# Second expert matrices loaded from ScalarE's own hardware queue instead of SyncE's

## The diff under test

SyncE keeps all first matrices and, in quarters, w2(30) and w2(31); it also still loads w2(0). w2(1) to w2(29) are issued by ScalarE, both halves at once, after it has copied y of the expert before out of PSUM. SyncE's order is now w1 alone, each half as soon as its slot is read.

```diff
-            def reload_w2(i, e):
-
-                sp.wait_ge(w2_used, i)
-                load_w2(e, 0)
-                sp.wait_ge(y_done, i)
-                load_w2(e, 1)
...
                 with sp.Fori(0, (CAUGHT_UP - 1) // 2) as pair:
                     e = 2 * pair + 1
-                    reload_w2(i0 + e, e)
                     reload_w1(i0 + e + 3, e + 3, 0)
-                    reload_w2(i0 + e + 1, e + 1)
                     reload_w1(i0 + e + 4, e + 4, 1)
-                reload_w2(i0 + CAUGHT_UP, CAUGHT_UP)
                 x = CAUGHT_UP + 3
                 sp.wait_ge(w1_used, 3 * (i0 + x) - 4)
                 load_w1(x, 0, 0)
-                reload_w2(i0 + CAUGHT_UP + 1, CAUGHT_UP + 1)
                 sp.wait_ge(h_ready[1], i0 + x - 1)
                 load_w1(x, 0, 1)
                 with sp.Fori(0, (EXPERTS - 4 - CAUGHT_UP - 3) // 2) as pair:
                     e = 2 * pair + CAUGHT_UP + 2
-                    reload_w2(i0 + e, e)
                     reload_w1(i0 + e + 2, e + 2, 1)
-                    reload_w2(i0 + e + 1, e + 1)
                     reload_w1(i0 + e + 3, e + 3, 0)
                 for x, slot, landed in ((EXPERTS - 3, 1, w1_later_in), (EXPERTS - 2, 0, w1_late_in), (EXPERTS - 1, 1, w1_last_in)):
-                    reload_w2(i0 + x - 2, x - 2)
                     for q in range(4):
...
+            def load_w2(e):
+
+                for j in range(W2_LOADS):
+                    rows = slice(j * W2_ROWS * P, (j + 1) * W2_ROWS * P)
+                    eng.dma_start(w2[:, j * W2_ROWS:(j + 1) * W2_ROWS, :],
+                                  w_exp_out[0, e, rows, :].rearrange("(p b) n -> p b n", b=W2_ROWS)).then_inc(w2_in[j], 16)
+
             def one_round(r):
...
                 read_y(i0)
-                with eng.Fori(1, EXPERTS - 2) as e:
+                load_w2(1)
+                with eng.Fori(1, EXPERTS - 3) as e:
                     i = i0 + e
                     read_cab(i)
                     read_actT(i)
                     sigmoid(i + 1)
                     read_y(i)
+                    load_w2(e + 1)
+                i = i0 + EXPERTS - 3
+                read_cab(i)
+                read_actT(i)
+                sigmoid(i + 1)
+                read_y(i)
                 i = i0 + EXPERTS - 2
```

## The computation

```python
def expert_block(args):
    tok_b, gate_b, e = args
    xb = x_pad[tok_b]
    h = xb @ w1[e] + b1[e]              # w1[e]: 1024 x 2048
    y = clamped_swiglu(h) @ w2[e] + b2[e]   # w2[e]: 1024 x 1024
    return y * gate_b[:, None].astype(y.dtype)
```

## Baseline

| | before |
|---|---|
| median time | 1084.34 us |
| profiled execution: time, span | 1082.32 us, 1080.2 us |
| PE busy | 1026.9 us (95%) |
| ACT busy | 121.4 us (11%) |
| DVE busy | 223.1 us (21%) |
| HBM traffic over the span | 395 GB/s |
| share of SyncE's queue q1 | 93.2% of 16 engines |
| share of ScalarE's queue q10 | 0.0% |
| TensorE idle before L898 (first layer), put down to w1 loads | 25.3 us |
| TensorE idle before L973 (second layer), put down to w2 loads | 10.2 us |

### Profiler output for the unedited kernel

How to read it: one execution, slowest core, us unless ns; L and a number is a source line. 1 busy time by engine, 2 the same in 40 slices (tenths; PEclk the granted TensorE clock), 3 DMA queues, 4 the chain that set the end, 5 groups by cost and what they waited for, 6 DMA issues and landing times.

```text
span 1080.2 us, 14156 instructions
## 1 busy us (share of the span) xinstructions
PE 1026.9 (95%) x6013; PEld 430.7 (40%) x6013; DVE 223.1 (21%) x536; ACT 121.4 (11%) x231; POOL 12.9 (1%) x25
## 2 busy tenths in 40 slices
PE   9999999999999999999999999999999999999995
PEld 7865554333333333333333333333333333333331
DVE  3354343111111111111111111111111111111111
ACT  1123141000000000000000000000000000000011
POOL 0120000000000000000000000000000000000000
PEclk9999999999999999999999999999999999999998
DMA  9942697999999999999999999999999999999994
GB/s 347 377 121 116 274 408 308 386 431 431 433 431 431 428 430 436 428 407 422 431 434 433 428 427 430 431 430 430 431 431 428 439 432 427 428 427 427 428 422 184
DMA packets 33320, 427.33 MB, mean 396 GB/s; under 512 B 5392, under 2 KB 5840, under 8 KB 15024
## 3 DMA queue, kind: packets, MB, share of 16 engines
q1 hardware_dynamic: 32512, 425.19, 93.2%
q0 software_dynamic: 624, 1.73, 0.6%
q10 hardware_dynamic: 160, 0.07, 0.0%
HBM read 425.90 MB, written 1.05 MB: 395 GB/s over the span
## 4 chain that ended last, share of the span: by engine, by line
PE 62%; DMA 35%; DVE 1%; issue 1%; SPq 1%; ACT 0%; DVEq 0%
PE psum L898 25%; DMA ring<-in_w_exp_in 23%; PE psum L973 14%; DMA ring<-in_w_exp_out 12%; PE psum L618 5%; PE psum L613 4%; PE psum L877 3%; PE psum L868 3%; PE psum L759 3%; PE psum L938 1%; PE psum L918 1%; PE psum L946 1%; PE psum L604 1%; DMA g_rows<-in_norm_ffn_g 0%; PE psum L957 0%
## 5 line engine op out<-in xcount | busy, mean ns | idle before, releaser
L898 PE MATMUL psum<-ring,state 128*64 128x512 f32 x2048 | 488.2, 609 | 27.2 <-DMA ring<-in_w_exp_in 25.3
L898 PEld LDWEIGHTS psum<-ring,state 128*64 128x64 f32 x2048 | 139.2, 138 | 279.1 <-issue 251.5
L973 PE MATMUL psum<-ring,state 128*64 128x512 f32 x1024 | 227.1, 593 | 10.2 <-DMA ring<-in_w_exp_out 10.2
L1503 DVE TENSOR_TENSOR state<-psum,g_perm 128x512 f32<-128x512 f32 x32 | 22.1, 691 | 628.0 <-PE psum L868 628.0
L1052 ACT ACTIVATE state<-psum 128x512 f32<-128x512 f32 (+1 forms) x104 | 55.0, 529 | 792.7 <-PE psum L938 297.5
L973 PEld LDWEIGHTS psum<-ring,state 128*64 128x64 f32 x1024 | 72.0, 137 | 153.6 <-issue 132.5
L877 PE MATMUL psum<-state 64*128 64x512 f32 x256 | 63.6, 615 | 0.7 <-ACT state L1052 0.7
L868 PEld LDWEIGHTS psum<-sel,state 128*128 128x128 bf16 x1536 | 53.8, 118 | 26.1 <-issue 25.1
L868 PE MATMUL psum<-sel,state 128*128 128x64 bf16 x1536 | 57.4, 198 | 0.7 <-DVE sel L1497 0.4
L618 PE MATMUL psum<-ring 128*128 128x256 f32 x256 | 56.2, 380 | 0.5 <-DVE ring L1264 0.5
L618 PEld LDWEIGHTS psum<-ring 128*128 128x128 f32 x256 | 48.3, 190 | 7.9 <-issue 0.9
(11 more groups left out here) (201 smaller groups left out, 342.9 us busy)
## 6 DMA issues: line engine op xcount, KB each, us to landing
ring<-in_w_exp_in SPq DMA_DIRECT2D x56, 4096.0 KB, 28.0
ring<-in_w_exp_out SPq DMA_DIRECT2D x60, 2048.0 KB, 20.1
ring<-in_w_exp_in SPq DMA_DIRECT2D x15, 2048.0 KB, 30.8
ring<-in_w_in SPq DMA_DIRECT2D x6, 2048.0 KB, 16.1
ring<-in_w_exp_out SPq DMA_DIRECT2D x8, 1024.0 KB, 26.4
ring<-in_w_out SPq DMA_DIRECT2D x2, 2048.0 KB, 11.5
ring<-in_w_in SPq DMA_DIRECT2D x4, 512.0 KB, 6.9
ring<-in_w_exp_in SPq DMA_DIRECT2D x2, 1024.0 KB, 6.1
```

Of the source, the lines that this page charges most:

```text
L898: ins = mm(psum[half * 64:half * 64 + 64, H0 + n, :], xT[:, slot, k, :], w1[slot][:, k, cols], start=(k == 0), stop=(k == KC - 1))
L973: ins = mm(psum[half * 64:half * 64 + 64, at, :], lhs, weights[:, k, half * NW:(half + 1) * NW], start=False, stop=(k == KC - 1))
L1503: v.tensor_tensor(xT[:, buf, :, :], psum[:, TURNED, :].rearrange("p (k s) -> p k s", k=KC), g_perm[:, :].rearrange("p (k a) -> p k a", a=1 ...
```

## Timing with the edit

The edit cost 2.6% of the run time.

The changed kernel took 1111.84 us (median of 4 runs, 1107.98 to 1115.44), the kernel before 1083.49 us beside it (median of 4): a ratio of 1.0263, interval 1.0243 to 1.0283. It is 28 us slower.

What follows compares the result with a forecast made beforehand. The prediction took the weights' transfer to bound the experts, with nothing to gain; TensorE's remaining work would come about 17 us later at the end: 1084.3 + 17 = 1101 us, range 1084 to 1112.

Steps and rivals of the forecast that it cites:

- The kernel is bound by the transfer and nothing is to be gained: Experts' loop: 29.2 us each is 12.58 MB at 430 GB/s; no byte goes away or can come sooner.
- w1 gets two thirds where both queues are full: Experts' loop: engines alternate packets, w1 has 32 KB rows; w2 takes 29 us, its loop 37 us instead of 29.2.
- w1 runs ahead until its queue is dry part of the time, and the loop is back at the transfer's pace: Experts' loop: TensorE falls behind, then the loop returns to 29.2 us with the transfer full, TensorE staying behind the bytes.
- The price is paid at the end, about 17 us: Last experts: w1(31) lands before second layer 29, the queue then idles; TensorE's remaining work comes about 17 us later.
- 19.5 us of w1(31), less 2 us of waits: Kernel's end: w1(31), 8.39 MB or 19.5 us, lands early; some 2 us of TensorE's waits go; about 17 us lost.
- Sharing by bytes would cost only some 4 us: Experts' loop, other case: w2 lands in 19.5 us, inside the 21.6 us allowed; only some 4 us lost.
- Two queues move 1% more: Weights' transfer, rival: about 1% over 430 GB/s with w2 in time, over 850 us gives 1076 us; faster had chance 0.14.

## Looking back

### Why the prediction was right, and where its sum fell short

The main cause: with both queues full, the DMA engines take one row of each in turn, and w1's rows are twice as long as w2's. So w1 gets about two thirds of the bytes and lands before it is needed, and w2, which is needed first, lands late. TensorE falls behind the bytes and is still behind when they run out: after the change it worked 17 us past the end of the weights' transfer, before it 4 us. With w1's rows halved to 16 KB, and nothing else changed, the changed kernel took 1089.5 us instead of 1111.8.

- *The kernel is bound by the transfer and nothing is to be gained.* Right. From 200 to 1040 us the DMA share was 1.00 before and after, and no version with two queues was faster than the kernel before.
- *w1 gets two thirds where both queues are full.* Right. With w1's issue held back so that both matrices start together, 81 rows of each moved in 10 us, 2.65 MB against 1.33, the loop of w2 took 37.8 us (37 forecast), and the kernel 1242 us.
- *w1 runs ahead until its queue is dry part of the time, and the loop is back at the transfer's pace.* Right. In one load of w2 (issued at 620 us) the trace has w1 at 1.15 of 1.36 MB from 620.5 to 624 us, no w1 at all from 628 to 632, and w1 again at 1.05 of 1.74 MB from 632 to 636, after its next half was issued at 629.1. Waits for w1 vanished, those for w2 rose from 10.2 to 53.1 us.
- *The price is paid at the end, about 17 us.* The mechanism was right, the size was off: it is 28 us, and 1111.8 us lies at the very edge of the range of 1084 to 1112. The term "19.5 us of w1(31), less 2 us of waits" took for granted that the transfer keeps its pace and that w1(31), the last first matrix, lands just as second layer 29 begins. Second layer 29, which has to run before w2(30) can be issued, in fact began 31.0 us later than before (1051.9 against 1020.8 us). Before, w1(31) landed 23.6 us after that layer began (1044.4 less 1020.8). After, it landed at 1045.9 us, 1.5 us later by the clock, and 6.0 us before the layer began. 23.6, 1.5 and 6.0 make the 31 us that stand in place of the 19.5. From the start of that layer to the end of the last one it took 42.2 us instead of 45.7, so 3.5 us were gained there (2.8 of them waits) and not 2, which leaves 27.5 us of the profiled span.
- *Sharing by bytes would cost only some 4 us.* Tested with equal rows: with w1 in 16 KB rows w2 got half of the bytes (3.47 against 3.39 MB in 16 us), and the kernel lost 6.9 us, 5.1 of which the kernel before also loses with such rows (1087.8 against 1082.7 us).
- *Two queues move 1% more.* They moved less, 426 against 429 GB/s.

The second queue as such is not the cause. With all loads on one queue, but w1 ahead of w2, the kernel took 1098.3 against 1082.7 us, so the order alone costs 15.6 us. Nor is the late issue of w2 the main part: with its first half issued in the middle of the second layer, as before the change, the kernel took 1102.5 us.

The traces say where each version pays. The first column is how much later than in the kernel before the weights' transfer ended (at full share), the second how much longer than its 4.1 us TensorE worked behind that, to the end of the last second layer; both in us, from the profiled executions.

| version | transfer ends later | TensorE behind it |
|---|---|---|
| one queue, w1 ahead of w2 | 2.0 | 14.0 |
| the changed kernel | 14.6 | 12.9 |
| the changed kernel, w2's first half issued earlier | 10.0 | 12.6 |
| the changed kernel, w1 in 16 KB rows | 2.4 | 4.9 |

TensorE's lag costs 13 to 14 us in each of the first three, where w1 runs ahead. The 12 us between the order alone on one queue and the changed kernel are all in the end of the transfer: some 7 us of it is the hole near the end (8.8 us against 1.5), and the rest, about 5 us, the slower transfer. With w2's first half issued earlier the hole is nearly gone (0.35 us), the slower transfer is not (424 GB/s up to 1040 us).

What stays open is why the transfer was slower: 426 GB/s from 200 to 1040 us in the changed kernel against 430 on one queue with w1 first. Two queues alone do not show it: with 16 KB rows two queues moved 428 GB/s and one queue 427. Open is also what the longer second layers (250.9 against 232.3 us of TensorE in all, at a granted clock of 0.972 against 0.996) add to the lag and to the hole, as no run took them away by themselves.

### What to carry to other kernels

A kernel that is bound by its transfers has one thing left to lose, the order of the bytes, and one queue in the order of need keeps it for nothing. Two queues gave it away here: each got a share by the size of its rows, not by what was needed next. So before moving a stream to its own queue, compare row sizes and ask how long its buffer's loop (load, use, issue) may take. A DMA share of 1.00 doesn't show such a loss; it shows in which matrix the waits are on, and in how long TensorE still works when the last weights are in (17 us instead of 4).

### What the runs showed of the hardware

- Two full hardware queues, SyncE's and ScalarE's, were served row by row: 81 rows each of 32 and 16 KB in 10 us, and one row of each per DMA engine in 1.83 us. With 16 KB rows in both it was one to one in bytes too, 2.10 and 2.18 MB in 10 us. The Trainium skill's DMA: Bandwidth & Descriptors, section Issuing engines are not separate DMA queues, says that loads from several engines run on the same 16 DMA engines and that a second issuer saves only the issuing time. Here nothing was saved, and the change as a whole cost 28 us.
- Halving the rows from 32 to 16 KB, with two transfers in place of one, cost 5 us on one queue (1087.8 against 1082.7 us), at 427 instead of 429 GB/s.
- A wait of several us slowed the work behind it. Windows of the changed kernel around its wait of 4.88 us, which ended at 675.2 us:

```profile
672.00:675.20 3.20, 0.00 (x0) 0.00 (x0) 0.00 (x0) 0.00 (x0) 0.00 (x0) 0.71 1.06 456
675.20:681.30 6.10, 6.07 (x18) 1.90 (x20) 0.00 (x0) 0.00 (x0) 0.00 (x0) 0.59 1.00 430
681.30:690.00 8.70, 8.70 (x42) 2.70 (x38) 0.00 (x0) 0.98 (x2) 0.00 (x0) 1.00 0.96 403
```

  The granted clock fell while TensorE stood still and was 0.59 on average over the next 6.1 us, that is 1.2 GHz (0.5) for most of them and then 2.4 GHz (1.0), so the 16 matmuls of the rest of that second layer took 6.09 us. After a wait of 1.06 us in another expert the same 16 took 3.68 us. The many waits of at most 1.2 us in the kernel with w1 first on one queue cost no clock (0.996), though they add up to as much.
